# Opening transfers in another order, and the mixer's norm summed by eight products of ones

## The edit

Opening: the `kd` block is sent ahead of x, `kv0` ahead of x's second part, `kv1` between its third and fourth. ScalarE and VectorE split them at the matching places. TensorE takes `kv0` alongside `kd` from the first k-tile, four k-tiles of `kv1` after four of both, then all three for 4, 5 and for 6, 7; the products for the first norm come after all of `kv1` and no longer in its middle. Twenty and four calls of `keep_busy` stand where 25 and twice five stood. Mixer norm: the reduction over eight tiles on VectorE is gone; eight products of ones (66 columns each) accumulate in PSUM. Three calls of `keep_busy` stand before them and six after. `x2` is made in four parts of two tiles instead of two parts of four, and each of the first four up blocks waits for its own part. The transfers of the last twelve blocks wait for all four.

```diff
@@ -409,15 +408,15 @@
             def load_table(out, table):
                 sp.dma_start(out, table).then_inc(s_tab, 16)
 
+            load("kd")
             load_x(0)
             sp.dma_start(vec[:, :], vectors).then_inc(s_vec, 16)
-            load("kd")
+            load("kv0")
             load_x(1)
-            load("kv0")
             load_x(2)
+            load("kv1")
             load_x(3)
             load_x(4)
-            load("kv1")
             load("B0")
             load_table(mask32[:, :], score_mask)
             load_table(rot_1[0:ROPE, :], cos)
@@ -446,7 +445,7 @@
             sp.wait_ge(s_ol, RT)
             for name in late[19:-12]:
                 load(name)
-            sp.wait_ge(s_x2, 2)
+            sp.wait_ge(s_x2, 4)
             for h in range(2):
                 sp.dma_start(gain_l[h * OWN:(h + 1) * OWN, :],
                              gains[1:2, h * BANK:(h + 1) * BANK].broadcast_to([OWN, BANK])).then_inc(s_gain, 16)
@@ -548,23 +547,23 @@
                     .then_inc(s_xhia, 1)
 
             sc.preload_act_table_set("natural_log_exp_and_others")
+            upper("kd")
             act.wait_ge(s_x[0], 16)
             squares(0)
-            upper("kd")
+            upper("kv0")
             act.wait_ge(s_vec, 16)
             act.wait_ge(s_x[1], 16)
             x_upper(1)
             squares(1)
-            upper("kv0")
             act.wait_ge(s_x[2], 16)
             x_upper(3)
             squares(2)
             squares(3)
+            upper("kv1")
             act.wait_ge(s_x[3], 16)
             x_upper(5)
             squares(4)
             squares(5)
-            upper("kv1")
             act.wait_ge(s_x[4], 16)
             x_upper(7)
             squares(6)
@@ -820,22 +819,22 @@
                 ve.scalar_tensor_tensor(xlo[:, k, :], x32[:, k, :], gain, xhi[:, k, :].bitcast(F32), ALU.mult,
                                         ALU.subtract).then_inc(s_xlo, 1)
 
+            lower("kd")
             dve.wait_ge(s_x[0], 16)
             dve.wait_ge(s_vec, 16)
             x_parts(0)
-            lower("kd")
+            lower("kv0")
             dve.wait_ge(s_x[1], 16)
             x_parts(1)
             dve.wait_ge(s_x[2], 16)
             x_parts(2)
-            lower("kv0")
             x_parts(3)
+            lower("kv1")
             dve.wait_ge(s_x[3], 16)
             x_parts(4)
             x_parts(5)
             dve.wait_ge(s_x[4], 16)
             x_parts(6)
-            lower("kv1")
             x_parts(7)
             dve.wait_ge(s_sq, KD)
             ve.tensor_tensor(sqk[:, 0:4, :], sqk[:, 0:4, :], sqk[:, 4:8, :], ALU.add).then_inc(s_sqadd, 1)
@@ -1108,7 +1107,6 @@
             ve.tensor_tensor(att_n[:, :, :], att_n[:, :, :], over(rstd_a[:, :], HEADS), ALU.mult).then_inc(s_attn, 1)
 
             dve.wait_ge(s_mixsq, 2)
-            ve.tensor_reduce(sum_p[:, :], mix_sq[:, :, :].rearrange("p m q -> p q m"), AX.X, ALU.add).then_inc(s_mixsum, 1)
             dve.wait_ge(s_gc, 1)
 
             def mix_gains(dst, gain):
@@ -1122,9 +1120,9 @@
             dve.wait_ge(s_rp, 1)
             dve.wait_ge(s_xw, 2)
             done()
-            for half in range(2):
-                t = slice(4 * half, 4 * half + 4)
-                step(ve.tensor_tensor(mix_gf[:, t, :], mix_gf[:, t, :], over(rstd_p[:, :], 4), ALU.mult))
+            for i in range(4):
+                t = slice(2 * i, 2 * i + 2)
+                step(ve.tensor_tensor(mix_gf[:, t, :], mix_gf[:, t, :], over(rstd_p[:, :], 2), ALU.mult))
                 done()
                 ve.tensor_tensor(x2[:, t, :], mix_gf[:, t, :], xwf[:, t, :], ALU.add).then_inc(s_x2, 1)
             step(ve.tensor_tensor(mix_g[:, :, :], mix_g[:, :, :], over(rstd_p[:, :], KD), ALU.mult))
@@ -1218,24 +1216,27 @@
             FRONT, BACK = range(4), range(4, KD)
 
             pe.wait_ge(s_ones, 1)
-            def keep_busy(n):
+            def keep_busy(n, bank):
                 for _ in range(n):
-                    mm(ps[:, 7, 0:P], ones[:, :], ones[:, :], start=True, stop=True)
-
-            keep_busy(25)
-            for ks in ((0,), (1,), (2,), (3, 4, 5), (6, 7)):
+                    mm(ps[:, bank, 0:P], ones[:, :], ones[:, :], start=True, stop=True)
+
+            keep_busy(20, 7)
+            tile("kd", (0,), follow=True)
+            keep_busy(4, 7)
+            tile("kv0", (0,), follow=True)
+            for ks in ((1,), (2,), (3,)):
                 tile("kd", ks, follow=True)
-                if ks[0] < 2:
-                    keep_busy(5)
-                else:
-                    tile("kv0", range(3) if ks[0] == 2 else ks)
+                tile("kv0", ks)
             tile("kv1", FRONT)
+            for ks in ((4, 5), (6, 7)):
+                tile("kd", ks, follow=True)
+                tile("kv0", ks)
+                tile("kv1", ks)
             pe.wait_ge(s_sqadd, 3)
             for i in range(3):
                 ins = mm(ps[:, i, HALF:HALF + THIRD], ones[:, :], sqsum[:, i * THIRD:(i + 1) * THIRD], start=True, stop=True,
                          skip_group_check=True)
             ins.then_inc(s_ss, 1)
-            tile("kv1", BACK)
             tile("B0", range(KD))
             pe.wait_ge(s_const, 1)
             pe.wait_ge(s_evac, TILE["kv1"] + 1)
@@ -1565,15 +1566,21 @@
                         ins.then_inc(s_used, 1)
                 if half == 0:
                     ins.then_inc(s_mix, 1)
-            pe.wait_ge(s_mixsum, 1)
-            mm(ps[:, 5, WIN:2 * WIN], ones[:, :], sum_p[:, :], start=True, stop=True, skip_group_check=True).then_inc(s_mixss, 1)
+            keep_busy(3, 4)
+            for half in range(2):
+                pe.wait_ge(s_mixsq, half + 1)
+                for m in range(4 * half, 4 * half + 4):
+                    ins = mm(ps[:, 5, WIN:2 * WIN], ones[:, :], mix_sq[:, m, :], start=m == 0, stop=m == KD - 1,
+                             skip_group_check=True)
+            ins.then_inc(s_mixss, 1)
+            keep_busy(6, 4)
 
             def up(c, i):
                 name = f"up{4 * c + i}"
                 pe.wait_ge(*landed(name))
                 w = block_of(name)
-                if c == 0 and i % 2 == 0:
-                    pe.wait_ge(s_x2, i // 2 + 1)
+                if c == 0:
+                    pe.wait_ge(s_x2, i + 1)
                 for kk in range(2):
                     for t in range(4):
                         ins = channels(UP_BANKS[c % 4], t * WIN, w[:, kk * BANK + t * P:kk * BANK + (t + 1) * P],
```

More of the change, by code:

```diff
@@ L199, in layer @@
         rstd_a = fixed("rstd_attn", [P, WIN])
-        sum_p = fixed("mix_square_sum", [P, WIN])
         rstd_p = fixed("rstd_post", [P, WIN])
@@ L323, in layer @@
                              "rstd_attn", "attn_gained", "attn_normed"))
-        s_mix, s_mixsq, s_mixsum, s_mixss, s_rp, s_x2, s_h1, s_h1sq, s_h1sum, s_h1ss, s_rf = (
-            sem(n) for n in ("mix_half_done", "mix_squared", "mix_squares_added", "mix_sums", "rstd_post", "x2_ready",
+        s_mix, s_mixsq, s_mixss, s_rp, s_x2, s_h1, s_h1sq, s_h1sum, s_h1ss, s_rf = (
+            sem(n) for n in ("mix_half_done", "mix_squared", "mix_sums", "rstd_post", "x2_ready",
                              "h1_ready", "h1_squared", "h1_squares_added", "h1_sums", "rstd_ffn"))
```

## The computation

```python
def rms_norm(x, gain):
    xf = x.astype(jnp.float32)
    y = xf * lax.rsqrt(jnp.mean(xf * xf, axis=-1, keepdims=True) + EPS)
    return (y * gain.astype(jnp.float32)).astype(x.dtype)
...
    hn = rms_norm(h, norm_mix_pre[l])
    q_c, kv_c, k_pe, z, xbc, dt_raw = split_cols(hn @ w_in[l], IN_SPLITS)
    attn = mla_group(q_c, kv_c, k_pe, q_a_norm[l], w_uq[l], kv_a_norm[l], w_ukv[l], cos, sin)
    ssm = ssd_group(z, xbc, dt_raw, ssm_conv_w[l], ssm_conv_b[l], ssm_dt_bias[l], ssm_A_log[l],
                    ssm_D[l], ssm_norm[l])
    mix = jnp.concatenate([rms_norm(attn, attn_out_norm[l]), ssm], axis=-1) @ w_out[l]
    h = h + rms_norm(mix, norm_mix_post[l])
    hn = rms_norm(h, norm_ffn_pre[l])
    h = h + rms_norm(conv_ffn(hn, w_up[l], ffn_conv_w[l], ffn_conv_b[l], w_down[l]), norm_ffn_post[l])
```

## Where the time went without the edit

| what | value |
|---|---|
| time, median of 3 runs | 282.8 us (281.96 to 284.14) |
| the profiled execution's own time | 282.21 us |
| its span, slowest core | 280.5 us (cores 277.1 to 280.5) |
| TensorE busy | 259.9 us, 93% |
| VectorE, ScalarE busy | 148.2 us, 91.0 us |
| TensorE in the chain that ended last | 84% of the span |
| granted TensorE clock, 0-40 us and 178-184 us | 1.00 |
| granted clock, 190-192, 196-198, 198-200, 205-260 us | 0.81, 0.72, 0.50, 0.81 |
| TensorE busy in 192-194, 194-196, 196-198 us | 1.04, 0.49, 1.00 us of 2 |
| ten instructions of `keep_busy` (five calls) at clock 1.00 | 1.28 us |
| last of x landed, kv1 landed | by 16.49 us, 18.09 us |
| products for the first norm (L1235) | 27.61 to 28.50 us |

### Profiler output for the unedited kernel

How to read it: one execution, slowest core, us unless ns; L and a number is a source line. 1 busy time by engine, 2 the same in 40 slices (tenths; PEclk the granted TensorE clock), 3 DMA queues, 4 the chain that set the end, 5 groups by cost and what they waited for, 6 DMA issues and landing times.

```text
span 280.5 us, 9130 instructions; the slowest of 8 cores (277.1 to 280.5 us)
## 1 busy us (share of the span) xinstructions
PE 259.9 (93%) x4081; PEld 240.3 (86%) x4081; DVE 148.2 (53%) x299; ACT 91.0 (32%) x193; POOL 11.6 (4%) x33
## 2 busy tenths in 40 slices
PE   8899999899998899999999989965899799999992
PEld 8899999899898899998778668865898799999971
DVE  3499679763487786873743330213546244444333
ACT  2661532441645233122232351101342222222241
POOL 8032000000000000100000000000000000000000
PEclk9999999999999999999999999998688888888887
DMA  6998998896089997222068999999898899998911
GB/s 158 287 272 225 253 306 263 262 308 213 2 234 287 304 286 242 76 75 74 5 191 265 306 284 299 281 287 321 291 300 287 255 280 283 268 314 259 272 56 37
DMA packets 18705, 64.99 MB, mean 232 GB/s; under 512 B 2208, under 2 KB 2344, under 8 KB 18666
## 3 DMA queue, kind: packets, MB, share of 16 engines
q1 hardware_dynamic: 18586, 64.28, 75.0%
q10 hardware_dynamic: 80, 0.13, 0.2%
HBM read 64.14 MB, written 0.26 MB: 230 GB/s over the span
## 4 chain that ended last, share of the span: by engine, by line
PE 84%; DVE 5%; DMA 3%; ACT 3%; issue 2%; SPq 1%; DVEq 0%
PE ps L1214 29%; PE ps L1206 9%; PE ps L1589 8%; PE ps L1207 8%; PE ps L1208 8%; PE ps L1466 4%; PE ps L1195 3%; DMA x<-x_t_d 3%; PE ps L1437 3%; PE ps L1380 3%; PE ps L1438 2%; PE ps L1311 1%; DVE conv L887 1%; PE ps L1244 1%; PE ps L1354 1%
## 5 line engine op out<-in xcount | busy, mean ns | idle before, releaser
L1206 PE MATMUL ps<-x_hi,weights_hi 128*128 128x264 f32 (+1 forms) x208 | 61.2, 294 | 0.8 <-DVE x_lo L820 0.7
L1214 PEld LDWEIGHTS ps<-x,block 128*64 128x64 f32 x1408 | 54.5, 159 | 5.4 <-DMA block<-w_dn_d 2.0
L1207 PE MATMUL ps<-x_lo,weights_hi 128*128 128x264 f32 (+1 forms) x208 | 59.0, 284 | 0.0
L1208 PE MATMUL ps<-x_hi,weights_lo 128*128 128x264 f32 (+1 forms) x208 | 58.9, 283 | 0.0
L1214 PE MATMUL ps<-x,block 128*64 128x66 f32 x1408 | 54.0, 245 | 3.4 <-DVE x L1129 1.9
L1206 PEld LDWEIGHTS ps<-x_hi,weights_hi 128*128 128x128 f32 (+1 forms) x208 | 38.6, 185 | 2.0 <-issue 1.4
L1207 PEld LDWEIGHTS ps<-x_lo,weights_hi 128*128 128x128 f32 (+1 forms) x208 | 38.6, 186 | 0.1
L1208 PEld LDWEIGHTS ps<-x_hi,weights_lo 128*128 128x128 f32 (+1 forms) x208 | 38.4, 185 | 0.0
L1589 PE MATMUL ps<-block,act 128*64 128x256 f32 x176 | 28.2, 438 | 0.0
L887 DVE SCALAR_TENSOR_TENSOR conv<-xpad,halved_taps,conv 128x528 f32<-128x528 f32 x30 | 23.0, 768 | 5.3 <-ACT conv L610 4.5
L1151 DVE SCALAR_TENSOR_TENSOR ffn_conv<-up,halved_gate_taps,ffn_conv 128x64 f32<-128x64 f32 x44 | 10.6, 282 | 17.0 <-ACT ffn_conv L768 16.6
(11 more groups left out here) (233 smaller groups left out, 349.7 us busy)
## 6 DMA issues: line engine op xcount, KB each, us to landing
block<-w_up_d SPq DMA_DIRECT2D x44, 512.0 KB, 5.5
block<-w_dn_d SPq DMA_DIRECT2D x22, 512.0 KB, 5.5
block<-w_out_d SPq DMA_DIRECT2D x16, 512.0 KB, 5.2
block<-w_xs_d SPq DMA_DIRECT2D x8, 512.0 KB, 5.6
block<-w_z_d SPq DMA_DIRECT2D x8, 512.0 KB, 5.5
block<-w_uq_d SPq DMA_DIRECT2D x4, 512.0 KB, 5.1
x<-x_t_d SPq DMA_DIRECT2D x3, 528.0 KB, 10.9
block<-w_q_d SPq DMA_DIRECT2D x4, 384.0 KB, 4.8
```

Of the source, the lines that this page charges most:

```text
L1206: mm(out, hi[:, w], xhi[:, k, c0:c1], start=k == 0, stop=False)
L1207: mm(out, hi[:, w], xlo[:, k, c0:c1], start=False, stop=False)
L1208: ins = mm(out, lo[:, w], xhi[:, k, c0:c1], start=False, stop=k == KD - 1)
L1214: ins = mm(ps[h * HP:(h + 1) * HP, bank, col0:col0 + n], w[:, h * HP:(h + 1) * HP], moving, start=first, stop=last, skip_group_check=True)
```

## Timing with the edit

Slower: a run takes 6.3% more time than it did.

| | before | after |
|---|---|---|
| time, median | 282.61 us (4 runs, 281.96 to 284.14) | 300.48 us (4 runs, 299.26 to 300.56) |
| ratio after / before | | 1.0626, 95% interval 1.0564 to 1.0689 |
| the profiled execution's own time, its span | 282.21 us, 280.5 us | 299.26 us, 297.5 us |
| spans of the eight cores | 277.1 to 280.5 us | 275.0 to 297.5 us |

The change made the kernel 6% slower. The page after, slowest core: the span, TensorE's busy time, its busy tenths and the granted clock in 40 slices.

A forecast was written before the change was run, and what follows sets the result against it. TensorE was taken to bound the opening from 13.93 us, and the rest to run by TensorE at clock 0.81. Sum: 282.8 - 0.4 (opening) + 0.6 (mixer norm), about 283.0 us, range 280.9 to 284.8.

The forecast's parts named there:

- the wait for the rotated keys: Ahead of the query products: TensorE would arrive at 44.4 us and wait until 45.6 us, leaving 0.4 us of gain.
- a gain of 1.6 us: Opening: with kv0 about 1 us earlier, TensorE would run on from about 12.3 us and reach B0 about 1.6 us earlier.
- The opening: Start of the kernel up to the rotated keys: kv0 earlier, norm factor later, 0.4 us of gain kept.
- The pause: TensorE's forecast wait for the rotated keys, from 44.4 to 45.6 us.
- The mixer's norm: Norm behind the mixer: reduction (1.1 us) goes, fillers and eight products come, h1 later; costs about 0.6 us.
- the eight products: Mixer norm: products in place of the reduction, 1.1 to 1.6 us in all, ending with the fillers near 195.3 us.
- The eight small VectorE operations for four: Behind the mixer norm: eight small operations for four of 0.43 us make h1 later by about 0.7 us.
- The early start of the first two up blocks: Behind the mixer norm: first x2 perhaps 0.3 us earlier, up blocks faster, gain spent waiting for the sum of h squared.
- The sum without the clock's fall: Whole kernel: 282.8 - 0.4 + 0.6, about 283.0 us.
- The strongest way to the other side: Whole kernel: key chain holds nothing up, 1.6 us stay, clock after the mixer gives 1 us: about 280.3 us; faster 0.08.
- the slower side: Whole kernel: slower by over 1%, chance 0.10.

## Afterwards

### Why the prediction was wrong

It said 283.0 us, between 280.9 and 284.8 us; measured were 300.48 us, against 282.61 us before, ratio 1.0626 (1.0564 to 1.0689).

**The cause of the outcome.** The change sends the products for the first norm behind all of kv1. The scale factor of the norm and, through VectorE, the rotated keys come 1.1 us later, while TensorE gets there earlier, so it idles 0.86 us at 45 us, right ahead of the dense products of the query projection. On 17 of 24 pairs of cores the granted clock then fell from 1.00 to 0.81, in the profiled execution on six cores at 50.5 to 52.5 us, and stayed there for about 160 us on each of the six. In the profiled execution of before it fell at 186 to 188 us on all eight cores and not earlier. One added wait that makes TensorE of the kernel before idle 0.99 us at this place gave 298.28 us against 281.52 us (ratio 1.0611); four filler products in the 0.86 us, with the whole change kept, gave 281.86 us against 281.52 us (ratio 1.0006, interval 0.9966 to 1.0046). The idle time is thus enough for the slowdown, and without it the slowdown is gone. The fall is a matter of chance all the same: with the norm products sent ahead of the last two k-tiles of kv1, the rest of the change kept and no idle time in the trace, the median was 281.94 us, but 2 of 40 pairs still fell early, in one execution of 303.64 us; the kernel before had none in 128 pairs.

**The step that failed** is the price of the wait for the rotated keys. The wait itself was forecast, from 44.4 to 45.6 us, and priced at its length: 1.2 us taken off a gain of 1.6 us. The clock of the 150 us behind it was left at 1.00 without a word; only the part behind the mixer was put at 0.81. This term, put at nothing, measured 17.4 us on core 6: 0.45 us ahead of before when the wait ended, TensorE was 16.9 us behind it when it started on the normed attention, since the wait had changed the clock of all that lies between. The rows of before held a warning: TensorE idled 1.44 us for the normed attention, started dense products at 183.49 us, and the clock went to 0.81 between 186 and 188 us. That fall was read as given, with no question what stood ahead of it. (Whether that idle time brings that fall was not tested.) The windows of core 6, before:

```profile
184.00:186.00 2.00, 2.00 (x76) 2.00 (x73) 0.00 (x0) 0.00 (x0) 0.00 (x0) 1.00 0.87 303
186.00:188.00 2.00, 2.00 (x70) 1.98 (x67) 0.00 (x0) 0.00 (x0) 0.00 (x0) 0.97 0.94 260
188.00:190.00 2.00, 0.95 (x30) 0.88 (x27) 0.00 (x0) 0.00 (x0) 0.00 (x0) 0.81 0.92 303
```

**The opening.** The latent block was to come 1 us earlier, with TensorE running on from 12.3 us; its first split began at 9.32 us in place of 11.05 us, and TensorE ran on from 11.69 us. The norm's factor was to come 1.2 us later; it was 1.1 us. TensorE was to come to the wait 1.6 us earlier than before; it came at 44.70 instead of 46.01 us, 1.3 us. The pause was to end at 45.6 us; it ended at 45.56 us, against 46.01 us before, so the gain of 0.4 us was 0.45 us there. This mechanism was right in direction, and near in size.

**The mixer's norm** was to cost about 0.6 us. Run by itself it cost 2.0 us (ratio 1.0071, interval 1.0025 to 1.0118; medians 282.84 and 281.04 us): the direction was right and the term too small. In that run cores 2 to 5 had the clock of before at this place, 0.81. On them the eight products alone took 2.24 to 2.25 us, more than the 1.1 to 1.6 us forecast, and the scale factor of the norm began 1.0 us later after the second squares than before, where the forecast had the products end about 0.2 us later. The eight small VectorE operations for four cost 0.4 us and not 0.7 us. Together the sum of h squared came 1.4 us later, where 0.6 us was the forecast. The early start of the first two up blocks was spent in the wait for that sum, as was forecast: after the whole change TensorE waited 2.60 us there instead of 0.36 us.

**The sum without the clock's fall** came out: with the whole change kept and four filler products in the idle time, the kernel took 281.86 us against 281.52 us (ratio 1.0006, so 0.2 us, interval -1.0 to 1.3 us), where the forecast was 0.2 us above before. This agreement may be luck in part. One of its two terms was too small, 2.0 us instead of 0.6 us, and if the two add up, the opening gained 1.8 us in the end and not 0.4 us; the intervals are too wide to tell, and no run measured the opening alone.

The strongest way to the other side was drawn on the faster side only; the slower side got a chance of 0.10 and no mechanism.

The Trainium skill, "TensorE: Matmul & The Clock Gate", section "Seeing it yourself", describes a peak-current limit that takes the TensorE of a whole die to 13/16 of its clock, 1.95 GHz, when three cores of the die run dense products. The level agrees: 13/16 is 0.81, the granted clock of the rows. The reach does not: after the change cores 0 and 1 were at 0.81 while cores 2 and 3 of the same die ran the same dense products at 1.00, up to 200 us, so here the measurement decides, and the unit is a pair of cores.

**What stays open.** Why an idle 0.86 us ahead of the dense stretch matters was not measured; the runs only show that it does, and not on every pair. Whether it is the idle time or the jump from idle to dense products that counts wasn't parted either. That light fillers (ones by ones) end it says that TensorE need not do useful or costly work in the gap.

### What to carry to other kernels

When a change opens an idle gap of TensorE right ahead of its densest products, don't price it at its own length: look at the granted clock behind every such gap that the kernel already has, and compare it core by core. If the gap can't be closed by order (here, sending the norm products ahead of the last k-tiles instead of behind them), four filler products in it were enough: no pair of 40 fell early, and with the order changed instead 2 of 40 did. And when a kernel on all cores becomes slower by much more than any wait has grown, read the spans of all cores first: two cores at 275 and 278 us beside six at 297 said at once that the order of the work was not what was slow.

### What the runs showed of the hardware that was not expected

- The clock falls by pairs of cores (0 and 1, 2 and 3, 4 and 5, 6 and 7), and by chance: with the pause in place on all eight cores, 17 of 24, 17 of 24 and 8 of 16 pairs fell early. The two cores of a pair never parted: in every execution of this case with figures by core, their mean clocks differ by at most 0.02.
- The early falls all lasted equally long. Twelve cores of three profiled executions fell early, between 50.5 and 53.5 us, and each came back to 1.00 after 159 to 160 us, between 210 and 213 us, through stages of very different density. Core 6 after the change (50.5 to 210.5 us) then fell again on the up-projection, where the windows show 0.97 in 222 to 224 us and 0.81 from 224 us to 280 us.
- The same 0.81 costs little in the last stage. Cores 0 and 4 after the change did not go back to 0.81; their clock was near 0.5 (1.2 GHz) in 222 to 224 us, behind the wait for the sum of h squared, and 1.00 (2.4 GHz) from 230 to 280 us. Yet their spans are 297.1 and 296.6 us against 297.5 us of core 6: in 230 to 280 us TensorE was busy for 43.9 and 43.7 us there and for 49.5 us on core 6, so what the clock gave went into waiting.
- An idle time elsewhere did nothing of the kind: core 6 before idled 1.14 us at 51 us, behind most of the dense stretch, and its clock stayed at 1.00 through the next stages.
